# Norm of layer 0 moved into the expert-mixing stage, last three blocks mixed tile by tile

### Which function is being tuned?

```python
for layer in range(DEPTH):                                    # DEPTH = 2
    mix = gated_deltanet(h, ...) if layer < 1 else mla_attention(h, positions, k_nope, k_rope, v_shared, ...)
    h = layer_norm(DEEPNORM_ALPHA * h + mix, ln_g[layer, 0], ln_b[layer, 0])
    h = layer_norm(DEEPNORM_ALPHA * h + peer(h, ...), ln_g[layer, 1], ln_b[layer, 1])

def peer(h, w_q, sub_keys, u_tab, v_tab):                     # 8 heads, 16 of 128 x 128 experts each
    ...
    hid = jnp.einsum('td,ted->te', xb, u_tab[ids])
    act = gate * jax.nn.gelu(hid, approximate=False)
    return jnp.einsum('te,ted->td', act, v_tab[ids])
```

### Which lines change?

The last three of the 128 value blocks are mixed token tile by token tile: TensorE does blocks 125, 126 and 127 for tile 0, then for tile 1, then for tile 2, and signals after each tile. The norm moves into the same stage: VectorE normalizes tile 3 first, then adds and normalizes tiles 0, 1, 2 as they are signalled; GpSimd adds the bias for the first two of the four, VectorE for the last two. Gain and bias are loaded during the mixing, into two buffers of gathered rows that are not used again. The four stores to `hs` are issued at the end of `p0e`, and only the gather in `mlap` waits for them. The first weights of the attention are now loaded at the start of `mlap`, `kv_a` second instead of fifth. Inside TileNorm, each use of `h[:, t, :]` becomes `self.tile[t]`.

```diff
@@ -888,28 +888,30 @@
 
-    def __init__(self, nc, s, h, ln_g, ln_b):
-        self.nc, self.h, self.ln_g, self.ln_b = nc, h, ln_g, ln_b
+    def __init__(self, nc, s, h, ln_g, ln_b, order=None, rooms=None):
+        self.nc, self.ln_g, self.ln_b = nc, ln_g, ln_b
         self.tiles = h.shape[1]
+        self.order = order or tuple(range(self.tiles))
+        self.tile = [h[:, t, :] for t in self.order]
         self.ON_POOL = self.tiles // 2
-        self.gain, self.bias = s.sb("gain", [P, D]), s.sb("bias", [P, D])
+        self.gain, self.bias = rooms or (s.sb("gain", [P, D])[:], s.sb("bias", [P, D])[:])
         self.stats, self.mv = s.sb("stats", [P, self.tiles, 2, 6]), s.sb("mv", [P, self.tiles, 2])
...
     def load(self, sp):
-        sp.dma_start(self.gain[:], self.ln_g.broadcast_to([P, D])).then_inc(self.loaded, 16)
-        sp.dma_start(self.bias[:], self.ln_b.broadcast_to([P, D])).then_inc(self.loaded, 16)
+        sp.dma_start(self.gain, self.ln_g.broadcast_to([P, D])).then_inc(self.loaded, 16)
+        sp.dma_start(self.bias, self.ln_b.broadcast_to([P, D])).then_inc(self.loaded, 16)
 
...
     def stat_step(self, dve, t):
-        v, h = self.nc.vector, self.h
+        v = self.nc.vector
         for half in range(2):
-            last = v.bn_stats(self.stats[:, t, half, :], h[:, t, half * BANK:(half + 1) * BANK])
+            last = v.bn_stats(self.stats[:, t, half, :], self.tile[t][:, half * BANK:(half + 1) * BANK])
         self.chain.link(last)
...
@@ -1041,8 +1043,6 @@
                 norm.load(sp)
-                if weights is not None:
-                    weights.load(sp, weights.FIRST)
                 if out is not None:
...
@@ -1163,6 +1163,7 @@
 
+                w.load(sp, w.FIRST)
                 sp.wait_ge(fetched, 16)
...
@@ -1170,6 +1171,7 @@
                 w.await_load(pool, "own_tokens")
+                pool.wait_ge(hs_stored, 16 * TT)
                 nc.gpsimd.indirect_dma_start(hq[:], None, hs, bass.IndirectOffsetOnAxis(ap=own[:], axis=0)).then_inc(fetched, 16)
...
@@ -1935,7 +1937,7 @@
 
-    FIRST = ("own_tokens", "positions", "own_positions", "qa", "kv_a", "gkv", "gq")
+    FIRST = ("own_tokens", "kv_a", "positions", "own_positions", "gkv", "qa", "gq")
     REST = ("uv", "qb", "uk", "out", "keysT", "slab0")
...
@@ -2445,12 +2447,15 @@
         mixes.widen(s)
+        free = [STEPS + i for i in range(2)]
+        norm = TileNorm(nc, s, acc, ln_g, ln_b, (TT - 1,) + tuple(range(DENSE_TILES)), [mixes.rows[i % mixes.RING] for i in free])
         vh = [s.sb(f"vh{i}", [P, D], F32R) for i in range(VS)]
...
         ops = [[s.ps(f"ops{t}_{half}", [P, BANK]) for half in range(HALVES)] for t in range(DENSE_TILES)]
-        v_high, act_high, summed, added, scaled = (s.sem(n) for n in ("v_high", "act_high", "summed", "added", "scaled"))
+        v_high, act_high, summed, tiled, added, scaled = (s.sem(n) for n in ("v_high", "act_high", "summed", "tiled", "added", "scaled"))
+        WHOLE = NKEYS - VS
         f32 = lambda ap: ap.bitcast(F32)
...
@@ -2461,25 +2466,44 @@
                         turns.load_values(sp, j)
+                sp.wait_ge(mixes.used, free[1] - mixes.RING + 1)
+                norm.load(sp)
+                for n, t in enumerate(norm.order):
+                    if n < norm.ON_POOL:
+                        sp.wait_ge(norm.done, n + 1)
+                    else:
+                        sp.wait_ge(norm.biased, n - norm.ON_POOL + 1)
+                    sp.dma_start(hs[:, t, :], acc[:, t, :]).then_inc(hs_stored, 16)
 
...
                     mixes.fetch_in_turn(pool, i, turns.v_low)
+                norm.on_pool(pool)
 
...
             def _(pe):
-                for m in range(NKEYS):
+                def mix(m, t):
+                    at = slice(t * P, (t + 1) * P)
+                    for n, (lhsT, rhs) in enumerate(((act_h, vh), (act_h, vl), (act_l, vh))):
+                        for half in range(HALVES):
+                            last = nc.tensor.matmul(ops[t][half][:], lhsT[m % 4][:, at], rhs[m % VS][:, half * BANK:(half + 1) * BANK],
+                                                    start=(m == 0 and n == 0), stop=(m == NKEYS - 1 and n == 2))
+                    return last
+
+                for m in range(WHOLE):
 
...
                     for t in range(DENSE_TILES):
-                        at = slice(t * P, (t + 1) * P)
-                        for n, (lhsT, rhs) in enumerate(((act_h, vh), (act_h, vl), (act_l, vh))):
-                            for half in range(HALVES):
-                                last = nc.tensor.matmul(ops[t][half][:], lhsT[m % 4][:, at], rhs[m % VS][:, half * BANK:(half + 1) * BANK],
-                                                        start=(m == 0 and n == 0), stop=(m == NKEYS - 1 and n == 2))
+                        last = mix(m, t)
                     last.then_inc(summed, 1)
+                for t in range(DENSE_TILES):
+                    for m in range(WHOLE, NKEYS):
+                        pe.wait_ge(turns.v_low, m + 1)
+                        pe.wait_ge(turns.act_low, m + 1)
+                        last = mix(m, t)
+                    last.then_inc(tiled, 1)
 
...
@@ -2494,6 +2518,7 @@
                         nc.scalar.mul(acc[:, TT - 1, :], acc[:, TT - 1, :], ALPHA).then_inc(scaled, 1)
+                norm.on_act(act)
 
...
@@ -2525,16 +2550,25 @@
 
-                dve.wait_ge(summed, NKEYS)
-                for t in range(DENSE_TILES):
-                    for half in range(HALVES):
-                        piece = acc[:, t, half * BANK:(half + 1) * BANK]
-                        nc.vector.scalar_tensor_tensor(piece, piece, ALPHA, ops[t][half][:], ALU.mult, ALU.add).then_inc(added, 1)
-                dve.wait_ge(added, DENSE_TILES * HALVES)
-                dve.wait_ge(mixes.used, STEPS)
-
-
-def peer_layer(nc, c, name, h, w_q, keysT, u_tab, uT_tab, v_tab, vp_tab, gates, early):
+                norm.begin(dve)
+                for n, t in enumerate(norm.order):
+                    if n == 0:
+                        dve.wait_ge(mixes.used, STEPS)
+                    else:
+                        dve.wait_ge(tiled, t + 1)
+                        for half in range(HALVES):
+                            piece = acc[:, t, half * BANK:(half + 1) * BANK]
+                            nc.vector.scalar_tensor_tensor(piece, piece, ALPHA, ops[t][half][:], ALU.mult, ALU.add).then_inc(added, 1)
+                        dve.wait_ge(added, n * HALVES)
+                    norm.stat_step(dve, n)
+                    norm.invert_step(dve, n)
+                    if n:
+                        norm.gain_step(dve, n - 1)
+                norm.gain_step(dve, TT - 1)
+                norm.end(dve)
+
+
+def peer_layer(nc, c, name, h, w_q, keysT, u_tab, uT_tab, v_tab, vp_tab, gates, early, ln_g, ln_b, hs, hs_stored):
 
...
@@ -2561,15 +2595,15 @@
                   ln_g[0, 0:1], ln_b[0, 0:1])
-        peer_layer(nc, c, "p0", h, peer_w_q[0], keysT[0], u, uT, v, vp, gates, early)
+        peer_layer(nc, c, "p0", h, peer_w_q[0], keysT[0], u, uT, v, vp, gates, early, ln_g[0, 1:2], ln_b[0, 1:2],
+                   hs.rearrange("(t p) d -> p t d", p=P), hs_stored)
         with Stage(nc, "layer1") as s1:
...
                                      kv_w_a, kv_norm_g, b_q_norm_g, b_w_qb, kv_w_uv, kv_w_ukT, b_w_out[0], keysT[1], w_q0)
-                normalize(nc, c, "ln01", h, ln_g[0, 1:2], ln_b[0, 1:2], hs.rearrange("(t p) d -> p t d", p=P), s2.sem("hs_stored"), weights)
-                own_attention(nc, c, h, hq, hs, weights, ln_g[1, 0:1], ln_b[1, 0:1])
+                own_attention(nc, c, h, hq, hs, hs_stored, weights, ln_g[1, 0:1], ln_b[1, 0:1])
             own_peer(nc, c, "ownp", h, hq, peer_w_q[1], slab0, weights.loaded["slab0"], keysT_own, uv1)
...
```

More of the change, by code:

```diff
@@ L924, in gain_step @@
         dve.wait_ge(self.centred, t + 1)
-        self.nc.vector.tensor_tensor(self.h[:, t, :], self.h[:, t, :], self.gain[:], ALU.mult).then_inc(self.gained, 1)
+        self.nc.vector.tensor_tensor(self.tile[t], self.tile[t], self.gain, ALU.mult).then_inc(self.gained, 1)
     def end(self, dve):
@@ L929, in end @@
             dve.wait_ge(self.gained, t + 1)
-            self.nc.vector.tensor_tensor(self.h[:, t, :], self.h[:, t, :], self.bias[:], ALU.add).then_inc(self.biased, 1)
+            self.nc.vector.tensor_tensor(self.tile[t], self.tile[t], self.bias, ALU.add).then_inc(self.biased, 1)
         dve.wait_ge(self.biased, self.tiles - self.ON_POOL)
@@ L937, in on_act @@
             act.wait_ge(self.inverted, t + 1)
-            self.nc.scalar.activation(self.h[:, t, :], self.h[:, t, :], ACT.Identity, bias=self.shift[:, t:t + 1],
+            self.nc.scalar.activation(self.tile[t], self.tile[t], ACT.Identity, bias=self.shift[:, t:t + 1],
                                       scale=self.inv[:, t:t + 1]).then_inc(self.centred, 1)
@@ L944, in on_pool @@
             pool.wait_ge(self.gained, t + 1)
```

(16 more changed lines are left out.)

### What does the profiler show before the change?

How to read it: one execution, slowest core, us unless ns; L and a number is a source line. 1 busy time by engine, 2 the same in 40 slices (tenths; PEclk the granted TensorE clock), 3 DMA queues, 4 the chain that set the end, 5 groups by cost and what they waited for, 6 DMA issues and landing times. The chain is left out here.

```text
span 2320.2 us, 29740 instructions; the slowest of 8 cores (2294.4 to 2320.2 us)
## 1 busy us (share of the span) xinstructions
PE 2058.4 (89%) x10883; PEld 1756.8 (76%) x10883; DVE 1534.0 (66%) x3328; ACT 809.1 (35%) x1489; POOL 580.3 (25%) x412
## 2 busy tenths in 40 slices
PE   6999799976998999999999989989999976986775
PEld 5877499966888998999899867778877864575332
DVE  3550765634689986787688567777788874446854
ACT  2223244332223564465366333333333323310000
POOL 2432100022320231132033323323333401011440
PEclk8999999978999999999999989999999988965898
DMA  4220000021325899989988989999999947047996
GB/s 127 93 91 19 2 1 1 1 91 46 99 78 183 238 288 287 269 288 294 302 270 289 315 279 328 328 313 332 331 339 325 334 132 274 3 135 278 340 341 231
DMA packets 200063, 482.31 MB, mean 208 GB/s; under 512 B 16080, under 2 KB 113840, under 8 KB 183280
## 3 DMA queue, kind: packets, MB, share of 16 engines
q1 hardware_dynamic: 101840, 235.56, 31.6%
q0 software_dynamic: 46224, 201.87, 26.7%
q10 hardware_dynamic: 51856, 43.00, 5.8%
HBM read 436.07 MB, written 44.30 MB: 207 GB/s over the span
## 5 line engine op out<-in xcount | busy, mean ns | idle before, releaser
L2043 PE MATMUL p0f_block_ps<-p0f_hTh,p0f_block_h 128*128 128x384 f32 (+1 forms) x1152 | 405.1, 352 | 34.4 <-ACT p0f_gel L2328 14.1
L2043 PE MATMUL p0f_block_ps<-p0f_hTh,p0f_block_l 128*128 128x384 f32 (+1 forms) x1152 | 395.9, 344 | 0.0
L2043 PE MATMUL p0f_block_ps<-p0f_hTl,p0f_block_h 128*128 128x384 f32 (+1 forms) x1152 | 395.8, 344 | 0.0
L2063 POOL DMA_INDIRECT p0h_tail<-in_u_dram,p0h_ids x128 | 153.8, 1201 | 505.3 <-DVE p0h_tail L2070 429.8
L2480 PE MATMUL p0e_ops<-p0e_vh,p0e_acth 128*128 128x512 f32 x768 | 239.5, 393 | 26.1 <-DVE p0e_actl L2509 26.1
L2043 PEld LDWEIGHTS p0f_block_ps<-p0f_hTh,p0f_block_h 128*128 128x128 f32 x1152 | 219.5, 191 | 46.1 <-issue 25.5
L2480 PE MATMUL p0e_ops<-p0e_vl,p0e_acth 128*128 128x512 f32 x768 | 238.0, 391 | 0.0
L2480 PE MATMUL p0e_ops<-p0e_vh,p0e_actl 128*128 128x512 f32 x768 | 237.8, 391 | 0.0
L2021 ACT CAST p0f_block_h<-p0h_tail 128x1024 fp32r<-128x1024 f32 x144 | 151.2, 1050 | 213.0 <-PE p0f_block_ps L2043 190.3
L2043 PEld LDWEIGHTS p0f_block_ps<-p0f_hTl,p0f_block_h 128*128 128x128 f32 x1152 | 219.7, 191 | 4.6
L2043 PEld LDWEIGHTS p0f_block_ps<-p0f_hTh,p0f_block_l 128*128 128x128 f32 x1152 | 218.9, 190 | 5.2
(11 more groups left out here) (498 smaller groups left out, 3819.1 us busy)
## 6 DMA issues: line engine op xcount, KB each, us to landing
p0h_tail<-in_uT_dram SPq DMA_DIRECT2D x128, 512.0 KB
p0h_tail<-in_vp_dram SPq DMA_DIRECT2D x42, 1024.0 KB
early<-p0f_gel ACTq DMA_DIRECT2D x128, 192.0 KB
p0h_spare<-in_vp_dram SPq DMA_DIRECT2D x22, 1024.0 KB
gdnp_raw<-in_a_w_in_dram SPq DMA_DIRECT2D x16, 1024.0 KB, 5.6
gates<-p0h_yard ACTq DMA_DIRECT2D x32, 512.0 KB, 7.8
p0e_ge<-early SPq DMA_DIRECT2D x42, 384.0 KB
p0h_spare<-gates SPq DMA_DIRECT2D x43, 256.0 KB
```

The lines of the kernel that those rows point to most:

```text
L2043: last = self.nc.tensor.matmul(self.bank[r % 2][:, 0:cols], w[:, k, :], x[:, k, 0:cols], start=(k == 0 and m == 0), stop=(k == KC - 1 and ...
L2063: self.nc.gpsimd.indirect_dma_start(self.rows[i % self.RING], None, self.u_tab, bass.IndirectOffsetOnAxis(ap=self.ids[:, i:i + 1], axis=0) ...
```

### What were the times without the change?

| | |
|---|---|
| time, 3 runs: median (lowest to highest) | 2359.68 us (2321.78 to 2535.9) |
| the profiled execution's own time | 2322.86 us |
| its span, slowest core | 2320.2 us |
| granted TensorE clock, mean of the core | 0.941 |
| busy: TensorE, VectorE, ScalarE, GpSimd | 89%, 66%, 35%, 25% |
| last block of `p0e` summed, from the span's start | 1899.7 us |
| first transpose of `mlap` | 1929.6 us |
| DMA between the two | 209 GB/s |

### What happened to the run time?

New time over old: 0.9951, so close to no change.

| | before | changed |
|---|---|---|
| time, median of 20 runs (lowest to highest) | 2329.62 us (2317.34 to 2535.9) | 2315.49 us (2306.04 to 2519.94) |
| profiled execution: its time, its span | 2322.86 us, 2320.2 us | 2311.67 us, 2309.9 us |
| ratio of the times, changed to before | | 0.9951, 95% interval 0.993 to 0.9972 |

The change makes the kernel half a per cent faster: 11.4 us by the ratio, with an interval of 6 to 16 us. The interval of the ratio doesn't contain 1, so the gain is clear of the noise. The three runs shown ahead are among the 20. The long times of both kernels come from disturbed runs with a lower TensorE clock, which the ratio leaves out.

What follows compares the result with a forecast made beforehand. Only a chain of small steps bounds the stretch between mixing and attention, VectorE's after the change. Transposes 13.5 us earlier, less 2 to 3 us waiting for kv_a, sum to -11 us against 2322.9: 2312 us, range 2300 to 2333.

Steps and rivals of the forecast that it cites:

- a chain of small steps: Between the mixing and the attention's transposes: nothing else bounds the kernel there; TensorE is idle 29.94 us.
- VectorE becomes its chain: After the change, additions, statistics, inverse and gain take 4.7 us per further tile; last bias step ends at 1912.9.
- counted one boundary: In the old idle gap before the attention: a stage boundary of 1.6 us, on the path.
- 4.6 us for the last store: In the old gap: the last store lands 4.6 us after its issue, and the next stage waits for it.
- the order by tiles costs TensorE little: End of the mixing: the last block's operands are ready at 1890.33, about when TensorE comes to it for tile 0.
- the transposes 13.5 us earlier: Start of the attention: the transposes start near 1916, 13.5 us earlier than before.
- the allowance of 1.5 us for VectorE sharing with GpSimd: In the norm after the change: 1.5 us added to VectorE's chain for sharing with GpSimd.
- the boundary took 2.0 us and not 1.6: Between the norm and the attention's transposes: 1.6 us added for the stage boundary.
- kv_a, issued only at the start of the attention, lands 7 to 8 us later: Start of the attention: kv_a (1.15 MB), issued behind stores still in flight, lands some 7 to 8 us later.
- TensorE waits 2 to 3 us for it: Behind the attention's transposes, which take 5.06 us: TensorE waits 2 to 3 us for kv_a, given back.
- the later weights had the slack: In the attention: weights after kv_a start loading later in their stage, but have slack.
- The strongest way to lose: Attention's loads: kv_a, qa and the gather queue behind each other in one DMA queue, stalling it 20 us; about 2332 us.

### Why was the prediction right?

**The main cause.** The time fell because TensorE's idle gap between the last expert matmul of layer 0 and the first transpose of the attention shrank by 15.2 us, from 30.2 to 15.0 (means of eight cores). Adding the parts up by the kernels that lacked one: the order by token tiles, which lets VectorE add and normalize tile 0 and begin tile 1 under TensorE, 5.0 us (with it undone the gap was 20.0); tile 3's norm ahead of the last matmul 2.3 us (with no overlap the gap was 22.3); the merged stage, with gain and bias loaded ahead and the stores awaited by the gather alone, 7.9 us. Within these 7.9 the store wait alone was worth 3.8 us when taken out of the kernel before (gap 26.4) and 2.6 when put back into the changed one (gap 17.6). The rest wasn't split by a run, but VectorE's timeline before shows where it lay (slowest core; the waits are in brackets):

```profile
1905.06 0.06 DVE L907 MEMSET ln_eps<- 128x1 f32 x1 [1.65 <-PEq L73]
...
1912.97 1.23 DVE L925 TENSOR_TENSOR trunk_h<-trunk_h,ln_gain 128x1024 f32<-128x1024 f32 x1 [2.83 <-DMA ln_bias<-in_ln_b_dram]
...
1929.67 0.48 DVE L1296 MEMSET mlap_freq<- 128x1 f32 x16 [4.52 <-PEq L73]
```

In the mean of the eight cores these are 1.65 us for one boundary more, 2.2 us of waiting for gain and bias (0.8 to 3.9 by core), which the changed kernel has loaded ahead, and 5.0 us between the last bias step and the attention, where the merged kernel without any overlap needs 2.0. VectorE's own steps took 1.0 us more. That makes 1.65 + 2.2 + 3.0 + 1.0 = 7.9 us.

**The bound.** The prediction said that nothing but a chain of small steps bounds this stretch, and that VectorE becomes its chain. Right: VectorE's work after the change is one chain of 20.0 us without a wait over 0.4 us, and with all of it put behind the last matmul the gap grew by just what had been overlapped.

It took the old gap apart less well, which the forecast doesn't depend on: it counted one boundary and 4.6 us for the last store. 4.6 is the median of the four stores. The last one landed after 3.6 us, a second boundary lies behind it, and 2.8 of the 20 us of the norm were the wait for gain and bias.

**The cost of the new order.** It said that the order by tiles costs TensorE little, as the last block's operands are ready about when they are wanted. Right: 0.5 us.

**The gap.** It forecast the transposes 13.5 us earlier; they came 15.2 us earlier. VectorE's chain was forecast at 20.0 us and took 20.0. The term that was too dear is the allowance of 1.5 us for VectorE sharing with GpSimd: two tiny steps took 1.01 and 1.88 us beside GpSimd's bias steps before, and 0.16 us each after, where they no longer fall beside them. Before (slowest core):

```profile
1914.36 2.33 POOL L945 TENSOR_TENSOR trunk_h<-trunk_h,ln_bias 128x1024 f32<-128x1024 f32 x1 [61.39 <-DVE trunk_h L925]
...
1915.70 1.01 DVE L920 SCALAR_TENSOR_TENSOR ln_shift<-ln_mv,ln_inv 128x1 f32<-128x1 f32 x1
```

After (slowest core):

```profile
1895.35 2.35 POOL L947 TENSOR_TENSOR trunk_h<-trunk_h,p0e_v_rows 128x1024 f32<-128x1024 f32 x1 [46.04 <-DVE trunk_h L927]
...
1898.52 0.16 DVE L922 SCALAR_TENSOR_TENSOR p0e_shift<-p0e_mv,p0e_inv 128x1 f32<-128x1 f32 x1
```

Two smaller misses nearly cancel: the boundary took 2.0 us and not 1.6, and TensorE ended 0.5 us later, which shortens the gap but wins nothing.

**What is given back.** It forecast that kv_a, issued only at the start of the attention, lands 7 to 8 us later and that TensorE waits 2 to 3 us for it. It landed after 6.3 to 8.2 us on the four cores that show it, and the wait was 2.4 us in the mean, 3.8 on the slowest core. But 1.1 us of this stretch were there before too, so that only 1.3 were given back by it. The step that was missing is TensorE's clock: the slowest core's stretches in the changed kernel read

```profile
1895.50:1910.20 14.70, 0.05 (x1) 0.00 (x0) 11.52 (x19) 3.07 (x4) 4.55 (x2) 0.62 0.34 136
1910.20:1916.90 6.70, 6.57 (x32) 6.37 (x32) 0.49 (x16) 3.99 (x7) 1.51 (x2) 0.55 0.44 99
1916.90:1920.40 3.50, 0.01 (x1) 0.04 (x1) 0.00 (x0) 1.88 (x3) 0.00 (x0) 0.89 0.96 297
1920.40:1924.00 3.60, 3.60 (x8) 2.57 (x9) 1.77 (x9) 0.00 (x0) 0.00 (x0) 0.50 0.95 329
1924.00:1928.00 4.00, 4.00 (x13) 2.94 (x12) 3.24 (x14) 0.94 (x3) 0.00 (x0) 0.70 0.94 271
1928.00:1932.00 4.00, 4.00 (x18) 3.11 (x18) 0.00 (x0) 0.40 (x1) 0.00 (x0) 1.00 0.93 283
```

and before, the kv_a matmuls of the slowest core, which began 1.2 us behind the transposes, ran at full clock from the first:

```profile
1929.60:1935.60 6.00, 5.07 (x33) 4.86 (x33) 5.23 (x37) 4.28 (x9) 1.51 (x2) 0.76 0.30 87
1935.60:1943.00 7.40, 7.40 (x31) 5.83 (x32) 0.48 (x2) 2.06 (x4) 0.00 (x0) 1.00 0.90 278
```

(columns: stretch, length, busy us of TensorE, weight loads, VectorE, ScalarE, GpSimd, then granted clock, DMA share, GB/s). Behind the wait for kv_a the clock is at 0.50, that is 1.2 GHz, and the kv_a matmuls took 16.6 us in the mean and up to 18.6 us, against 15.6 or 15.7 before on every core. On the four cores that waited 1.0 to 2.4 us they still took 15.6, on the four that waited 2.7 to 3.8 us 17.1 to 18.6. The Trainium skill, page "TensorE: Matmul & The Clock Gate", section "What's actually happening", says that the array's clock is halved once the engine has been idle and full again once it has been busy; the trace agrees, with 0.50 behind the idle 3.5 us and 1.00 from 1928 us on. Filling the gap ahead of the transposes with matmuls that nobody reads made the transposes 2.2 us shorter, but the wait for kv_a grew by 2.4 and the kv_a matmuls took 17.4 us: it won nothing, since kv_a came no sooner.

**The sum.** Forecast: 13.5 us won, 2 to 3 given back, 11 in all. Measured, as means to the start of the attention's next stage: 15.2 won; 0.3 given back in the transposes, 1.3 in the wait for kv_a, 1.0 in its matmuls; 12.7 kept. The stretch from the kv_a matmuls' end to that next stage is 36.7 us before and after, so the later weights had the slack that the forecast gave them. The count starts behind the 0.5 us that the new order costs TensorE; these come off. To the end of the kernel 11.0 us were kept, and the timed runs say 11.4. So the total was met partly by luck: a gain that was undersized by 1.7 us stood beside losses in the clock and further down that the forecast didn't have. The 1.7 us between 12.7 and 11.0 arise after the attention has begun its next stage, where profiled executions of one and the same code path differ by up to 4 us; 1.0 of them lies in a wait of TensorE for a slab of weights in the last expert layer (13.3 us before, 14.3 after). Whether the change has a part in them stays open.

**The other side.** The strongest way to lose was that kv_a, qa and the gather stand behind each other in one DMA queue and stall the attention for 20 us. It is real, though smaller, and the new order of the loads is what averts it: with kv_a behind qa again the first kv_a matmul came 8.2 us later, and the time from the last mixing matmul to the end was 420.2 us, where the kernel before had 420.6. So with the old order nearly the whole gain is gone, where the forecast had the kernel 9 us slower than before. The gather was held up neither by qa nor by the stores: in the changed kernel it waited last for its token numbers, on every core. The forecast named the order of the loads only as a danger; it is in fact a condition of the gain.

### What carries over to other kernels?

Where one engine ends a long accumulation over several tiles and another must then work on each, let the first finish tile by tile over its last few blocks: here 5.0 us less gap for 0.5 us more mixing, and the two engines' chains, taken from the trace step by step, forecast the gap within 2 us. When loads move behind a boundary, ask which one the first matmul behind it needs, and issue that one first: the wrong order held up that matmul by 8.2 us and took nearly the whole gain. Judge a change of a few microseconds by the stretch that it touches, on all cores, counted from the event before it: here the stretch was 14.9 to 15.1 us on every core, while the end of the stage ahead of it varied by 21 us between the cores before.

### What did the runs show of the hardware?

A short stall can cost more than its own length. With TensorE kept at full clock up to the attention, the 32 transposes took 3.4 us instead of 5.6. It then waited 4.8 us for the same load instead of 2.4, and on one core its clock was at 0.50 for the first 3.6 us of the matmuls behind that wait. These matmuls took 17.4 us in the mean instead of 16.6, so that in all 1 us was lost. Not every such stall costs this: on another core of the same kernel the matmuls behind a wait of 3.6 us took 15.6 us.

The same four stores of 512 KB took 4.6 us to land on the slowest core, and 3.8 to 8.5 us on all eight, where the first weights were loaded at the same time. In the changed kernel, where nothing else was loaded, they took 2.6 to 2.8 us (medians of the four stores).
